# Latent attention: the scores of two heads formed together, the rotated dimensions on the halves of the array's rows, and the query tiles taken from large to small

## What was changed

The heads go in pairs. A pair's projections of queries and keys all come before its tiles; its tiles go from the largest to the smallest, the two heads alternating; the scores of both heads' tile are formed in one step. For them, the rotated keys stand once in kr2, in both halves of the partitions, and the rotated product of each head is one over 64 partitions, the first head's on the lower half and the second's on the upper, one after the other into different PSUM banks; the plain products are added after them. VectorE and ScalarE take the two tiles of a step one after the other. The next pair's values are projected in the last nine turns of a pair. The fills with zeros and one copy per token tile are gone.

```diff
-        ckvT, kr2, qrT = take(2, L), [take(L), take(L)], take(4, T)
+        ckvT, kr2, qrT = take(2, L), take(L), take(4, T)
...
-                if s == 2:
-                    e.memset(kr2[0][64:P, :], 0.0).then_inc(*kr_zero.up())
-                    e.memset(kr2[1][0:64, :], 0.0).then_inc(*kr_zero.up())
...
-                    e.activation(kr2[0][0:64, pos:pos + n], four(la.bank[key])[0:64, 2, 0:n], ACT.Copy, bias=0.0).then_inc(*S.up())
-                    e.activation(kr2[1][64:P, pos:pos + n], four(la.bank[key])[64:P, 2, 0:n], ACT.Copy, bias=0.0).then_inc(*la.drain(key, "S"))
+                    e.activation(kr2[:, pos:pos + n], four(la.bank[key])[:, 2, 0:n], ACT.Copy, bias=0.0).then_inc(*la.drain(key, "S"))
...
-        TURNS = [NT - 1 - i // 2 if i % 2 == 0 else i // 2 for i in range(NT)]
+        TURNS = list(range(NT - 1, -1, -1))
...
         def mla_items():
 
-            yield from value_items(0) + qk_items(0)
+
+            yield from value_items(0)
             values = []
             for it in range(NT * MH + 3):
-                hh, turn = divmod(it, NT)
-                if hh < MH:
+                pair, turn = divmod(it, 2 * NT)
+                if pair < MH // 2:
                     if turn == 0:
-                        nexts = qk_items(hh + 1) if hh + 1 < MH else []
-                        if hh % 2 == 0 and hh // 2 + 1 < MH // 2:
-                            values = value_items(hh // 2 + 1)
-                    if nexts:
-                        yield nexts.pop(0)
-                    if values and (hh % 2 or turn >= 4):
+                        yield from qk_items(2 * pair) + qk_items(2 * pair + 1)
+                        if pair + 1 < MH // 2:
+                            values = value_items(pair + 1)
+                    elif values and turn >= 2 * NT - NS:
                         yield values.pop(0)
                 for d in (3, 2, 1, 0):
-                    if 0 <= it - d < NT * MH:
+                    if 0 <= it - d < NT * MH and (d or it % 2 == 0):
                         yield ("at", d, it - d)
 
         def attend(it):
 
-            hh, turn = divmod(it, NT)
-            qi = TURNS[turn]
+            pair, turn = divmod(it, 2 * NT)
+            hh, qi = 2 * pair + turn % 2, TURNS[turn // 2]
...
                 if d == 0:
-                    if it % NT == 0:
-                        e.wait_ge(*sd.empty(("qk", hh, len(PROJ) - 1)))
-                    for key, _, _ in parts:
-                        wait_all(e, part_bank(key).free(key))
-                    for key, p0, p1 in parts:
+                    two = [(0, it), (1, it + 1)]
+                    for u, one in two:
+                        if it % (2 * NT) == 0:
+                            e.wait_ge(*sd.empty(("qk", hh + u, len(PROJ) - 1)))
+                        for key, _, _ in attend(one)[5]:
+                            wait_all(e, part_bank(key).free(key))
+
+                    for x, (_, p0, p1) in enumerate(parts):
                         for c0 in range(p0, p1, 512):
                             c1 = min(p1, c0 + 512)
-                            o = part_bank(key).bank[key][0:n, c0 - p0:c1 - p0]
-                            mm(e, o, qn[hh % 2][:, mine], kn[hh % 2][:, c0:c1], True, False)
-                            m = mm(e, o, qrT[:, hh // 2, mine], kr2[hh % 2][:, c0:c1], False, True)
-                        m.then_inc(*part_bank(key).fill(key))
+                            for u, one in two:
+                                key, rows = attend(one)[5][x][0], HALVES[u]
+                                mm(e, part_bank(key).bank[key][0:n, c0 - p0:c1 - p0], qrT[rows, hh // 2, mine], kr2[rows, c0:c1], True, False)
+                    for u, one in two:
+                        for key, p0, p1 in attend(one)[5]:
+                            for c0 in range(p0, p1, 512):
+                                c1 = min(p1, c0 + 512)
+                                m = mm(e, part_bank(key).bank[key][0:n, c0 - p0:c1 - p0], qn[u][:, mine], kn[u][:, c0:c1], False, True)
+                            m.then_inc(*part_bank(key).fill(key))
...
                 if d == 0:
-                    e.wait_ge(*att_max.at(it + 1))
-                    if it >= 3:
-                        qb = attend(it - 3)[1]
-                        e.wait_ge(*sd.full(("tr", it - 3, key_groups(qb)[-1][0])))
-                    for u, (key, p0, p1) in enumerate(parts):
-                        e.activation(pb[0:n, p0:p1], part_bank(key).bank[key][0:n, 0:p1 - p0], ACT.Exp, bias=mx[0:n, 0:1], scale=SCALE,
-                                     accum_out=rsu[0:n, u:u + 1]).then_inc(*part_bank(key).drain(key, "S"))
+                    for one in (it, it + 1):
+                        _, _, _, n, _, parts = attend(one)
+                        pb, (mx, rsu, _) = Pb[one % 3], sm[one % 4]
+                        e.wait_ge(*att_max.at(one + 1))
+                        if one >= 3:
+                            qb = attend(one - 3)[1]
+                            e.wait_ge(*sd.full(("tr", one - 3, key_groups(qb)[-1][0])))
+                        for u, (key, p0, p1) in enumerate(parts):
+                            e.activation(pb[0:n, p0:p1], part_bank(key).bank[key][0:n, 0:p1 - p0], ACT.Exp, bias=mx[0:n, 0:1], scale=SCALE,
+                                         accum_out=rsu[0:n, u:u + 1]).then_inc(*part_bank(key).drain(key, "S"))
...
                 if d == 0:
-                    for u, (key, p0, p1) in enumerate(parts):
-                        bk = part_bank(key).bank[key]
-                        c0 = max(pos, p0)
-                        o = bk[0:n, c0 - p0:p1 - p0]
-                        e.wait_ge(*part_bank(key).full(key))
-                        e.tensor_tensor(o, o, causal[0:n, c0 - pos:p1 - pos], ALU.add).then_inc(*V.up())
+                    for one in (it, it + 1):
+                        _, _, pos, n, _, parts = attend(one)
+                        mx = sm[one % 4][0]
+                        for u, (key, p0, p1) in enumerate(parts):
+                            bk = part_bank(key).bank[key]
+                            c0 = max(pos, p0)
+                            o = bk[0:n, c0 - p0:p1 - p0]
+                            e.wait_ge(*part_bank(key).full(key))
+                            e.tensor_tensor(o, o, causal[0:n, c0 - pos:p1 - pos], ALU.add).then_inc(*V.up())
+                            e.wait_ge(*V.last())
+                            e.tensor_reduce(mx[0:n, u:u + 1], bk[0:n, 0:p1 - p0], AX.X, ALU.max).then_inc(*V.up())
                         e.wait_ge(*V.last())
-                        e.tensor_reduce(mx[0:n, u:u + 1], bk[0:n, 0:p1 - p0], AX.X, ALU.max).then_inc(*V.up())
-                    e.wait_ge(*V.last())
-                    if len(parts) > 1:
-                        e.tensor_tensor(mx[0:n, 0:1], mx[0:n, 0:1], mx[0:n, 1:2], ALU.max).then_inc(*V.up())
-                        e.wait_ge(*V.last())
-                    e.tensor_scalar(mx[0:n, 0:1], mx[0:n, 0:1], -SCALE, None, ALU.mult).then_inc(*att_max.up())
+                        if len(parts) > 1:
+                            e.tensor_tensor(mx[0:n, 0:1], mx[0:n, 0:1], mx[0:n, 1:2], ALU.max).then_inc(*V.up())
+                            e.wait_ge(*V.last())
+                        e.tensor_scalar(mx[0:n, 0:1], mx[0:n, 0:1], -SCALE, None, ALU.mult).then_inc(*att_max.up())
```

More of the change, by code:

```diff
@@ L2460, in build @@
         la = Banks(banks, *layers[0].ex.rest(), order)
-        lat_w, lat_sq, lat_root, lat_rows, lat_rms, lat_k, lat_q, kr_zero = (
-            signal("latent_" + n) for n in ("weights", "squares", "root", "rows", "rms", "key", "query", "key_zero"))
+        lat_w, lat_sq, lat_root, lat_rows, lat_rms, lat_k, lat_q = (
+            signal("latent_" + n) for n in ("weights", "squares", "root", "rows", "rms", "key", "query"))
         C_PARTS = [[(1, 0, KVL + ROPE)] if s == NT else [(0, KVL + ROPE, NC), (1, 0, KVL + ROPE)] for s in range(NS)]
@@ L2645, in dve_latent @@
                            [t_[0:n, :].rearrange("p (h c) -> p h c", h=MH) for t_ in own["tm"]], lat_q)
-        after_latent = la.totals + [(lat_q.sem, NT), (kr_zero.sem, 2), (lat_w.sem, 5)]
+        after_latent = la.totals + [(lat_q.sem, NT), (lat_w.sem, 5)]
         top[0] = base_wc
@@ L2714, in build @@
                 if d == 0:
-                    score_order.append((("sc", it), "S"))
-                    side_order += [(key, "S") for key, _, _ in parts[1:]]
+                    for one in (it, it + 1):
+                        score_order.append((("sc", one), "S"))
+                        side_order += [(key, "S") for key, _, _ in attend(one)[5][1:]]
                 elif d == 2:
@@ L2731, in last_scores @@
         def last_scores(hh):
-            return sc.full(("sc", NT * hh + NT - 1))
+            return sc.full(("sc", 2 * NT * (hh // 2 + 1) - 2 + hh % 2))
         def pool_mla(e):
@@ L2794, in pe_mla @@
                         e.wait_ge(*sd.empty(("tr", it, j0)))
```

(2 more changed lines are left out.)

## The program it belongs to

```python
def one_block(args):
    qn_b, qr_b, b_idx = args
    s = (jnp.einsum('bqhd,bkhd->bhqk', qn_b, kn, preferred_element_type=jnp.float32)
         + jnp.einsum('bqhr,bkr->bhqk', qr_b, kr, preferred_element_type=jnp.float32)) * ATTN_SCALE
    qpos = b_idx * Q_BLOCK + jnp.arange(Q_BLOCK)
    s = jnp.where(kpos[None, :] <= qpos[:, None], s, NEG_INF)
    p = jax.nn.softmax(s, axis=-1)
    return jnp.einsum('bhqk,bkhd->bqhd', p.astype(vv.dtype), vv)
```

## Where the time went without the edit

| | |
|---|---|
| time, median of three | 2188.95 us |
| profiled execution: its time, its span | 2186.3 us, 2184.6 us |
| TensorE matmuls busy | 1960.5 us (90% of the span) |
| VectorE, ScalarE, GpSimd busy | 807.5, 533.0, 188.3 us |
| mean granted TensorE clock | 0.948 |
| exponentials of this attention, first and last start | 1314.6 and 1643.0 us |

### One profiled run, no edit

The page is one execution under the profiler, slowest core; times in us unless marked ns, Lnnn a source line. Parts: engine busy times, 40 slices in busy tenths (PEclk is TensorE's granted clock), DMA queues, the critical chain, the costliest instruction groups (busy, mean ns, idle before and its releaser), DMA issues. The chain is left out here.

```text
span 2184.6 us, 27881 instructions
## 1 busy us (share of the span) xinstructions
PE 1960.5 (90%) x10832; PEld 1121.7 (51%) x10832; DVE 807.5 (37%) x1849; ACT 533.0 (24%) x1295; POOL 188.3 (9%) x283
## 2 busy tenths in 40 slices
PE   8999999889997948999967999999999975999990
PEld 4545554578444824444424657677674433444440
DVE  1115557767254452111114534444451124111115
ACT  1003334433011311111123433333331110111112
POOL 0000002001262201000002000000000000000003
PEclk9999999899998968999988999999999986999995
DMA  3500100020011128999983000000010007999986
GB/s 135 224 32 1 39 20 4 1 80 4 34 65 44 57 115 342 410 424 424 426 361 122 22 1 1 1 1 1 1 78 23 39 29 314 364 426 423 425 356 261
DMA packets 51389, 334.67 MB, mean 153 GB/s; under 512 B 6832, under 2 KB 7152, under 8 KB 33200
## 3 DMA queue, kind: packets, MB, share of 16 engines
q1 hardware_dynamic: 39376, 289.63, 32.6%
q0 software_dynamic: 11872, 43.13, 5.3%
HBM read 285.48 MB, written 47.25 MB: 152 GB/s over the span
## 5 line engine op out<-in xcount | busy, mean ns | idle before, releaser
L218 PE MATMUL psum<-arena 64*64 64x64 f32 (+9 forms) x9424 | 1813.4, 385 | 120.5 <-DVE arena L2070 26.8
L218 PEld LDWEIGHTS psum<-arena 128*128 128x128 f32 (+3 forms) x9424 | 966.7, 165 | 908.2 <-issue 794.6
L2178 DVE TENSOR_TENSOR arena<-psum,arena 128x256 f32<-128x256 f32 x50 | 21.2, 425 | 430.4 <-ACT arena L2228 421.5
L1538 ACT ACTIVATE arena<-arena 128x1024 f32<-128x1024 f32 x43 | 45.4, 1056 | 249.9 <-DVE arena L2921 101.6
L2264 POOL DMA_INDIRECT arena<-xn_rows,arena x50 | 47.1, 943 | 685.6 <-PE psum L2139 453.7
L2228 ACT ACTIVATE arena<-psum 128x256 f32<-128x256 f32 x50 | 19.2, 385 | 328.2 <-PE psum L218 328.2
L2834 ACT ACTIVATE arena<-psum,arena 128x1024 f32<-128x1024 f32 (+8 forms) x72 | 50.2, 699 | 188.6 <-DVE arena L2870 188.6
L1239 ACT ACTIVATE arena<-psum 128x256 f32<-128x256 f32 (+3 forms) x128 | 43.9, 356 | 101.4 <-PE psum L218 90.3
L2139 PE MATMUL psum<-arena 128*128 128x128 f32 x400 | 53.7, 279 | 15.6 <-DMA arena<-xn_rows,arena 15.6
L2221 ACT ACTIVATE arena<-psum 128x512 f32<-128x512 f32 x50 | 29.9, 597 | 148.0 <-PE psum L218 148.0
L2863 DVE TENSOR_TENSOR psum<-psum,arena 128x128 f32<-128x128 f32 (+2 forms) x72 | 20.4, 283 | 103.5 <-PE psum L218 103.2
(11 more groups left out here) (303 smaller groups left out, 1298.1 us busy)
## 6 DMA issues: line engine op xcount, KB each, us to landing
arena<-in_w_exp SPq DMA_DIRECT2D x64, 2048.0 KB, 18.7
arena<-in_w_exp SPq DMA_DIRECT2D x64, 1024.0 KB, 20.6
expert_rows<-arena SPq DMA_DIRECT2D x66, 512.0 KB, 15.8
arena<-in_x SPq DMA_DIRECT2D x16, 512.0 KB, 4.3
xn_rows<-arena SPq DMA_DIRECT2D x16, 512.0 KB, 2.6
arena<-in_w_out SPq DMA_DIRECT2D x8, 512.0 KB, 7.8
arena<-in_w_o SPq DMA_DIRECT2D x1, 4096.0 KB, 12.1
out<-arena SPq DMA_DIRECT2D x8, 512.0 KB, 4.2
```

Source lines behind the costliest of these rows:

```text
L218: return e.matmul(out, lhsT, rhs, start=start, stop=stop, skip_group_check=True)
L1538: return e.activation(junk, h[:, s, :], ACT.Square, accum_out=sq_sum[:, s:s + 1])
```

## Measured

Change in run time: +0.86%.

The changed kernel takes 2206.77 us (median of four, 2205.14 to 2209.50) against 2189.84 us (2187.75 to 2192.07) before: a ratio of 1.0086, 95% interval 1.0066 to 1.0106. It is slower by 16.9 us, where 31 us less had been forecast. The profiled execution takes 2209.5 us, its span is 2207.4 us.

What follows compares the result with a forecast made beforehand. TensorE was taken to bound the attention stretch. 2189 - 34 saved + 5 of new waits = 2160, less about 2 for the shorter last tile: 2158 us, 2147 to 2171 in 8 of 10.

Steps and rivals of the forecast that it cites:

- TensorE bounds the stretch: Attention stretch: TensorE busy 340.7 of 345.0 us, VectorE 146, ScalarE 127; time removed from TensorE leaves the end unless waits replace it.
- The products on the two halves of the rows run side by side: Two heads' rotated products, in different banks: 64-row products take 131 ns per record, 128-row ones 257, so half their time goes.
- They save 34 us: Rotated score products in attention: 22.4 + 6.0 + 4.3 us, and perhaps 1.5 of the short ones, together 34 us.
- New waits of 5 us, at the smallest tiles: End of a pair of heads: 3.3 us of instructions against 2 to 3 us of TensorE work, eight steps, 5 us.
- The way to the other side: f32 products of the two halves issued in turn, no 34 us saving, waits of 8 us: 2197 us; slower: 0.06.

## Looking back

### Why the prediction was wrong

The change was forecast at 2158 us; it takes 2206.8, against 2189.8 before. The main cause: forming the scores of two heads' tiles in one step leaves TensorE waiting. With that step undone, where the half-row products had been undone already, the kernel took 2197.3 instead of 2230.3 us: 32.8 us, taking each against the kernel before on its own chip. The half-row products give back 24.8 us (2230.3 us without them). The new order of tiles with the projections in a burst costs the remaining 8.9. 8.9 + 32.8 - 24.8 = 16.9 us, the measured loss; the three are differences between runs in a row, so they add up by construction.

- *TensorE bounds the stretch, so what leaves it leaves the end, unless a wait takes its place.* The first half held: with the schedule kept, the half rows took 24.8 us off the end. The condition decided: idle time of TensorE in the stretch rose from 4.3 to 29.4 us.
- *The products on the two halves of the rows run side by side.* Right: in the changed kernel two half-row records of 512 columns start together and the next come 0.43 us later, as after one full-row record. The Trainium skill, "TensorE: Matmul & The Clock Gate", Part 3, says that small products on separate row groups overlap, with 3.07 times the speed for four of 32 rows; the trace agrees in kind, with two at the price of one inside a run of half rows.
- *They save 34 us.* Mis-sized: 24.8. The forecast took half off, which holds inside a run of half rows, and put the changes between half and full rows at nothing. Around each change three records or more come about 0.1 us late (0.53 us instead of 0.43 between 512-column records), say 0.3 us in each of the 32 two-head steps: about 10 us, an estimate, close to the 9 us that are missing; no run tests it alone. In the step of the two smallest tiles, from the first score record to the first record behind the scores, the changes eat the whole gain: it takes 1.14 us (1572.70 to 1573.84) with half rows and 1.07 us (1589.59 to 1590.66) with full ones.
- *New waits of 5 us, at the smallest tiles.* This is the step that failed: the schedule costs 41.7 us with the same products as before. The forecast set the softmax chain of one tile against the work of small tiles, eight times. It overlooked two places. At the start of each pair the chain of the two largest tiles runs against the smallest tiles' transposes and products: 3.55 us of wait in three pairs, partly because ScalarE's copy stands behind both heads' exponentials; in the first pair, with nothing ahead, TensorE waits as long for the first tile's division. And in every second turn no scores stand between a tile's transposes and its product with the values, so the product waits for the copy: 0.47 to 1.47 us, wherever no value projection lies between. It was the single-head step that had put scores there each turn.
- *The waits were reckoned as idle time alone.* The waits of the trace, 30.0 us with the half rows undone and 11.2 with the two-head step undone too, explain 18.8 of the 32.8 us. A part of the rest is the clock: from 1285 to 1700 us its mean is 0.96 in the first of these two runs and 0.99 in the second. In the second pair of the changed kernel, the stretch from the value products after the 3.55 us wait to the next pair of transposes took from 1422.35 to 1437.90 us, in the third the same work from 1515.21 to 1528.04, 2.7 us less:

```profile
1422.35 1.23 PE L218 MATMUL psum<-arena 128*128 128x128 f32 x4 [3.55 <-ACT arena L2849]
1423.37 2.13 PE L2793 MATMUL psum<-arena 128*128 128x128 f32 x9
1425.42 8.34 PE L218 MATMUL psum<-arena 64*128 64x512 f32 x34
...
1437.90 1.04 PE L2793 MATMUL psum<-arena 128*128 128x128 f32 x8
```

```profile
1415.00:1440.00 25.00, 20.37 (x105) 14.16 (x105) 12.64 (x33) 7.99 (x20) 0.00 (x0) 0.86 0.00 1
1508.00:1533.00 25.00, 20.37 (x113) 13.70 (x113) 13.92 (x35) 8.00 (x20) 0.00 (x0) 1.00 0.00 1
```

  The granted clock is 0.86 around the first and 1.00 around the second: part of the first ran at the lower level, 1.2 GHz. By the means of 0.96 and 0.99, the clock is worth about 0.03 x 415 = 12 us between the two runs, an estimate from one profiled execution of each; with the 18.8 us of idle time that leaves about 2 of the 32.8 us open.
- *The way to the other side was that the halves run in turn, 2197 us.* The time did end on the other side, but by the schedule that brings the halves together.

How much belongs to the order in the queues is only bounded: moving the second head's softmax behind the copies gave 6.7 us, moving its plain product as well another 7.1, to 2192.7 us, and new waits on the division took the place of some. Not tried were a form with half rows in steps of a single head, and one that changes between half and full rows less often.

### What to carry to other kernels

A product that is packed two to the array has to bring its two parts together in time, and the price of that is paid in the pipeline around it: before counting the gain, count the changes between packed and full products, and list for each turn what stands on the bounding engine between a result and the work that needs its copy, and in which order the helping engines' queues take the rest. On an engine without idle time, work that stands between two dependent steps may be there as their cover, and moving it opens a wait. Sum a saving from the starts of records in dense runs, and take waits as more than their idle time.

### What the runs showed of the hardware

- Two half-row f32 records of 512 columns on different halves of the rows start together, and the next follow after 0.43 us, as after one full-row record: half the price inside a run.
- At each change between half and full rows some records come about 0.1 us late (0.53 us after the one before instead of 0.43). At 144 columns that is more than the halves save: 1.14 us for a step instead of 1.07.
- The same wait of 3.55 us was followed by a mean granted clock of 0.86 in one pair of heads and 1.00 in the next, with the same work around it.
- An idle row understates a stop: the two transposes ahead of such a wait count 0.38 us busy, while nine in a run take 1.15 us, 0.13 each.
